# Second pair of expert weights loaded during the last projection, expert rows scattered by index

## The chip, the cores and the metric

The kernel runs on one core of a Trainium2 chip. The metric is the device time of one execution in microseconds; the text compares medians of several runs. The profile is of one execution, and its times count from the start of its span.

## The reference

The program is one layer of a streaming encoder for 640 tokens: 512 of a prompt and 8 x 16 of running requests, with the same weights. Two kinds of self-attention, a memory cross-attention and a mixture of experts follow each other, each added to the residual stream. The part that the change concerns is the mixture of experts on the normed rows `x` (640 x 1024, float32):

```
g_idx  = argmax(x @ w_group + b_group)                    # one of 4 groups
e      = (x @ w_erouter + b_erouter)[group g_idx]         # 8 experts of that group
top_p, top_i = top_k(softmax(e), 2)                       # two experts per token
gate   = g_p * top_p / sum(top_p)
out[t] = sum over the two: gate * ((silu(x @ w1[e]) * (x @ w3[e])) @ w2[e])
```

There are 32 experts; `w1` and `w3` are 1024 x 512, `w2` is 512 x 1024, so an expert has 6 MB and all of them 192 MB. 1280 (token, expert) rows are computed. The result is added to the stream, normed and written out.

## The kernel before

The program is written out by hand, in stages ("blocks") with a barrier of all engines at each end. Within a stage each engine has its own instruction list, and semaphores order them. SP issues the weight loads on its own queue; they run in the order of issue.

**Weights.** Up to the experts, weights and caches pass in chunks of 2 MB through `ring`, six places of 128 x 4096 floats. `load_chunks` (L187) issues a chunk once `used`, which TensorE raises, says that its place is free. Chunks 48 to 53 (`W_MOE`) are the six weight tiles of experts 0 and 1.

**The memory attention of the prompt** (`prompt_attention("mp", ...)`, L2295) loads three cache chunks while it runs. An earlier attention, `"dp"` (L2272), also has an argument `blank`: POOL clears a tile `zero`, and SP writes it over the last 20 of the 36 blocks of 128 rows of `ys`, the buffer for expert rows in HBM (L809), and waits for that write before its stage ends.

**The last projection** (`residual_block("rm", ...)`, L2300) goes through five tiles of 128 tokens. Each float32 factor is split into a high part (ACT, L209) and a rest (DVE, L214), three products are summed, DVE adds the result to `hN`, ACT norms the tile into `xs`, TensorE transposes it (L1470) and computes the router's logits (L1459). SP first loads the router and chunks 48 and 49. Then, tile by tile, it writes `hN` to `mixed_rows` (`hrows`) and `xs` to `ffn_rows` (L1444, L1446), and waits for all of them before the barrier.

**The expert stage** (`moe_block`, L1728). SP loads chunks 50 to 53. DVE computes the routing and from it a plan: experts in pairs, and for each pair as many blocks as its larger expert has times 64 rows. In a block of 128 rows, rows 0 to 63 belong to one expert of the pair and rows 64 to 127 to the other; what an expert lacks is padding. The first `FIXED` (2) experts keep their places, so that pair 0 is known to be experts 0 and 1; the other 30 are ranked by their number of rows, neighbours form pairs, and `R_PLACE` (L2364) puts the smallest pair first, then the largest, the second smallest, the second largest, and so on. DVE writes the plan (L2141 to L2145, which raises `planned`), then the list `idx` of tokens for each row of each block (L2148); padding has an index out of bounds, which the gather leaves out.

Weights of even pairs lie in `ring`, those of odd pairs in a second ring, `ring1`. After `planned`, SP loads pair 1 (`load(None, 1)`). For pair p + 2 it waits until the last block of pair p has finished its `w1` matmuls, loads the two `w1` tiles, waits in the same way for `w3` and `w2`, and loads those (L1829 to L1832).

A block goes so: POOL gathers its rows into `xg` (L1865), TensorE transposes them (L1924), DVE multiplies by the gain into `xT` (L2156), TensorE multiplies by `w1` and `w3` (L1943), ACT and DVE form `silu(.) * (.)` (L1991, L2165), TensorE transposes that (L1951), ACT copies it (L1995), TensorE multiplies by `w2` (L1960), DVE copies the result to `yb` (L2170, L2171). ACT stores all 128 rows of `yb` to the block's place in `ys` (L2000). POOL gathers the rows of block q + 1 when TensorE has transposed those of block q. DVE overwrites `yb` only when the store of the block before has landed. TensorE runs 45 warm-up matmuls (L273) between the lists and the first block.

When all stores have landed, ACT tells POOL, which fetches each token's two rows from `ys` in 10 indirect transfers (L1885); DVE adds them with their gates (L2195), the rows are normed (L2207) and stored (L133).

Of the kernel before, what the change touches and what calls it, by code (L numbers as in the profile page):

```python
# [55 lines left out]
FIXED = 2  # L56

Q_AHEAD = 3

# [17 lines left out]
def build(nc, a):  # L77
# [37 lines left out]
    with top:  # L115
# [71 lines left out]
        def load_chunks(sp, c0, c1):  # L187

            for c in range(c0, c1):
                assert parts(c)  # L190
                if c >= SLOTS:
                    sp.wait_ge(used, c - SLOTS + 1)
                for dst, src in parts(c):
                    sp.dma_start(dst, src).then_inc(landed[c % SLOTS], 16)

# [554 lines left out]
        def prompt_attention(tag, kind, qX, kX, vN, out, pb=None, pt=None, lamcol=None, chunk_range=None, blank=None,  # L750
# [25 lines left out]
            with ExitStack() as c:  # L776
# [24 lines left out]
                with nc.Block() as block:  # L801
# [11 lines left out]
                    if diff:  # L813
                        @block.gpsimd
                        def _(pool):
                            nc.gpsimd.memset(zero[:, :], 0.0).then_inc(bz, 1)

                            keys_stored(pool)
# [575 lines left out]
        def residual_block(tag, xT, hN, c0, chunk_range, gain, load=None, mem=None, rows=None,  # L1394
                           router=None, hrows=None, ahead=None):
# [9 lines left out]
            with ExitStack() as c:  # L1405
                xH = dual(c, tag + "xH", [P, KT, NTOK])
# [12 lines left out]
                h_kept = sem(c, tag + "hk") if rows is not None else None  # L1419
# [8 lines left out]
                with nc.Block() as block:  # L1428
                    @block.sync
                    def _(sp):  # L1430
# [10 lines left out]
                        if rows is not None:  # L1441
                            for t in range(T):
                                sp.wait_ge(ev, 2 * t + 2)
                                sp.dma_start(hrows[t * P:(t + 1) * P, :], hN[:, t, :]).then_inc(h_kept, 16)  # L1444
                                sp.wait_ge(scaled, nm + t + 1)
                                sp.dma_start(rows[t * P:(t + 1) * P, :], xs[:, (nm + t) % 2, :]).then_inc(  # L1446
                                    written[(nm + t) % 2], 16)
                        if rows is not None:
                            for i in range(2):
                                sp.wait_ge(written[i], 16 * ((T + 1 - i) // 2))  # L1450
                            sp.wait_ge(h_kept, 16 * T)

                    @block.tensor
                    def _(pe):
# [20 lines left out]
                        for g, (t, half) in enumerate(groups):  # L1475
# [5 lines left out]
                            for k in range(KT):  # L1481
# [4 lines left out]
                                ins = products(ps[g % NBANKS][:, :], xH[:, k, t * P:(t + 1) * P], xT[:, k, t * P:(t + 1) * P],  # L1486
# [14 lines left out]
                    def _(act):  # L1501
# [4 lines left out]
                        for n in range(nj):  # L1506
                            t = n - nm + 1
                            if 0 < t < T:
                                split.high(act, xH[:, :, t * P:(t + 1) * P], xT[:, :, t * P:(t + 1) * P])
# [15 lines left out]
                            nc.scalar.activation(xs[:, n % 2, :], source(n), ACT.Copy, scale=rs[:, n:n + 1]).then_inc(scaled, 1)  # L1525
                            if nm and n == nm:
                                act.wait_ge(read, nm)
                                for k in (0, KT // 2):
                                    mem[4].high(act, mem[3][:, k:k + KT // 2, :], mem[1][:, k:k + KT // 2, :])

                    @block.vector
                    def _(dve):
# [23 lines left out]
                        for g, (t, half) in enumerate(groups):  # L1556
                            if half == 0 and t + 1 < T:
                                o = (t + 1) * P
                                split.low(dve, xH[:, :, o:o + P], xT[:, :, o:o + P])
# [14 lines left out]
                        read_out(nj - 1)  # L1574

# [152 lines left out]
        def moe_block(xs, ys, hrows):  # L1728
# [3 lines left out]
            with ExitStack() as c:  # L1732
# [3 lines left out]
                ring1 = sb(c, "ring1", [P, 6, 4096])  # L1736
                landed1 = [sem(c, f"landed1_{j}") for j in range(6)]
                xg = sb(c, "xg", [P, D])
                idx = sb(c, "idx", [P, NBLK + 1], U32)
                ix = sb(c, "ix", [P, 2], U32)  # L1740
# [9 lines left out]
                hh = sg  # L1750

# [6 lines left out]
                def scratch(home, *shape):  # L1758
# [3 lines left out]
                    for x in shape:  # L1762
# [37 lines left out]
                 out_ready, out_stored, waited, all_stored) = (sem(c, "e_" + n) for n in (  # L1800
                     "copied", "gathered", "turned", "xT_ready", "w1_done", "w3_done", "silu_done", "hid_done",
                     "hid_turned", "hT_ready", "w2_done", "out_ready", "out_stored", "waited", "all_stored"))
# [4 lines left out]
                def w(j, t):  # L1807
                    if t:
                        return ring1[:, j, :].rearrange("p (k n) -> p k n", n=512 if j < 4 else 1024)
# [6 lines left out]
                with nc.Block() as block:  # L1816
                    @block.sync
                    def _(sp):
                        load_chunks(sp, W_MOE + 2, W_MOE + SLOTS)

                        def load(p, t):

                            end = None if p is None else sp.value_load(plan[0:1, bass.ds(p + NBLK, 1)], min_val=1, max_val=NBLK)
                            at = [ORDER + 2 + x if p is None else p * 2 + (ORDER + 4 + x) for x in range(2)]
                            experts = [sp.value_load(plan[0:1, bass.ds(o, 1) if p is not None else slice(o, o + 1)],
                                                     min_val=0, max_val=NE - 1) for o in at]
                            for j in range(6):
                                if j % 2 == 0 and end is not None:
# [6 lines left out]
                        load(None, 1)  # L1835
# [15 lines left out]
                    def _(pool):  # L1851
# [16 lines left out]

                        pool.wait_ge(idx_ready, 1)
# [113 lines left out]
                    def _(act):  # L1983
# [13 lines left out]
                        def store_rows(q):  # L1997

                            act.wait_ge(out_ready, q + 1)
# [395 lines left out]
```

## Time and profile before

| | us |
|---|---|
| median of three runs | 1321.17 (1320.55 to 1324.46) |
| the profiled execution | 1314.69 |
| its span | 1312.9 |
| TensorE (PE) busy | 1122.4 |
| PE loading weights (PEld) | 737.8 |
| VectorE (DVE) busy | 448.5 |
| ScalarE (ACT) busy | 312.9 |
| GpSimd (POOL) busy | 76.0 |

325.8 MB are moved in the span. [...] The trace has each float32 matmul of the experts twice, so that a block has 64 up matmuls, 32 for each of `w1` and `w3`. "SPq" is SP's issue queue: the duration beside it is that of issuing, and the transfers run after it. "DMA share" is the mean busy share of the core's 16 transfer engines; a little over 1 is full. "Idle before" in brackets is how long an engine stood before an instruction, and what ended it.

### The profile page before, as it was taken

To read this page: it belongs to the slowest core of one execution; us is meant where nothing else is said; L and a number is where in the kernel's file an instruction comes from. 1 tells how busy PE (TensorE), PEld (TensorE's weight loads), DVE (VectorE), ACT (ScalarE), POOL (GpSimd) and SP (SyncE) were. 2 spreads that over 40 slices of the span, in tenths; PEclk is the share of its full clock that TensorE was granted. 3 is DMA by queue.
4 is the path that set the end of the run, shared out by engine and by line. 5 is a ranking of instruction groups with operands and counts; after the bars stand their busy time and mean duration, and the time that the engine had idled before them with its cause. 6 is when DMAs were issued, how large, how long until landed. Compare 5 with 4: busy or idle time off the path is not lost. (4 is left out here: it accounts for less than half of the span.)

```text
span 1312.9 us, 16868 instructions
## 1 busy us (share of the span) xinstructions
PE 1122.4 (85%) x6470; PEld 737.8 (56%) x6471; DVE 448.5 (34%) x1031; ACT 312.9 (24%) x720; POOL 76.0 (6%) x109
## 2 busy tenths in 40 slices
PE   5999989998787989899899939999999987787870
PEld 4977557777466867798668835444444432223220
DVE  5432644534766354603454251101111010000106
ACT  7121644202466343303344200000000000000002
POOL 3110002000000000000000001000000000000003
PEclk9999999999989989899999959999999999889995
DMA  8213322235906025415074169999999999999986
GB/s 280 73 58 142 132 75 76 73 113 202 399 16 230 1 87 209 161 64 192 1 268 187 80 272 396 429 426 429 401 416 428 429 428 429 426 428 427 429 360 254
DMA packets 73276, 325.80 MB, mean 248 GB/s; under 512 B 17233, under 2 KB 18018, under 8 KB 60930
## 3 DMA queue, kind: packets, MB, share of 16 engines
q1 hardware_dynamic: 64082, 299.81, 56.9%
q0 software_dynamic: 5104, 13.15, 2.7%
q10 hardware_dynamic: 4032, 12.06, 2.3%
q8 instruction: 38, 0.62, 0.2%
q14 instruction: 20, 0.16, 0.0%
HBM read 294.52 MB, written 35.15 MB: 251 GB/s over the span
## 5 line engine op out<-in xcount | busy, mean ns | idle before, releaser
L1943 PE MATMUL bank<-ring,xT 128*64 128x512 f32 x1152 | 265.7, 618 | 39.1 <-DMA ring<-in_w 37.5
L1943 PEld LDWEIGHTS bank<-ring,xT 128*64 128x64 f32 x1152 | 97.3, 143 | 204.8 <-issue 184.3
L1960 PE MATMUL bank<-ring,hT 128*64 128x512 f32 x576 | 127.6, 594 | 16.2 <-ACT hT L1995 14.0
L2165 DVE TENSOR_TENSOR sg<-bank,sg 128x512 f32<-128x512 f32 x18 | 12.5, 692 | 281.3 <-PE bank L1943 281.3
L1960 PEld LDWEIGHTS bank<-ring,hT 128*64 128x64 f32 x576 | 47.6, 137 | 83.7 <-issue 83.7
L214 DVE TENSOR_TENSOR ring_r<-ring,ring_r 128x512 fp32r<-128x512 f32 x128 | 80.2, 688 | 20.9 <-ACT ring_r L209 20.6
L255 PE MATMUL bank<-ring_r,nH_r 128*128 128x512 f32 x200 | 80.6, 403 | 0.3 <-PE bank L257 0.3
L257 PE MATMUL bank<-ring_r,nT_r 128*128 128x512 f32 x200 | 79.0, 395 | 0.0
L256 PE MATMUL bank<-ring_r,nH_r 128*128 128x512 f32 x200 | 78.9, 395 | 0.0
L209 ACT CAST ring_r<-ring 128x512 fp32r<-128x512 f32 x128 | 70.1, 619 | 22.0 <-PEq L1638 14.2
L1991 ACT ACTIVATE sg<-bank 128x512 f32<-128x512 f32 x18 | 10.7, 597 | 259.3 <-PE bank L1943 259.3
L257 PE MATMUL bank<-ring_r,mixT_r 128*128 128x512 f32 x160 | 63.3, 396 | 0.0
L273 PE MATMUL bank<-ident 128*128 128x128 f32 x338 | 48.3, 307 | 11.4 <-PEq L1589 5.2
L2170 DVE COPY yb<-bank 128x512 f32<-128x512 f32 x18 | 12.5, 692 | 132.0 <-PE bank L1960 132.0
L273 PEld LDWEIGHTS bank<-ident 128*128 128x128 f32 x338 | 46.2, 221 | 13.5 <-issue 13.4
L1995 ACT COPY hT<-bank 128x512 f32<-128x512 f32 x18 | 10.5, 585 | 177.8 <-PE bank L1951 177.8
L257 PEld LDWEIGHTS bank<-ring_r,nT_r 128*128 128x128 f32 x200 | 37.5, 188 | 9.3
L255 PEld LDWEIGHTS bank<-ring_r,nH_r 128*128 128x128 f32 x200 | 37.6, 188 | 8.8 <-issue 0.5
L256 PEld LDWEIGHTS bank<-ring_r,nH_r 128*128 128x128 f32 x200 | 37.6, 188 | 8.3
L1079 PE MATMUL bank<-ident,ring 128*128 128x128 f32 x256 | 34.7, 288 | 7.6 <-PEq L801 7.6
L255 PE MATMUL bank<-qnH_r,ring_r 128*128 128x320 f32 x128 | 39.8, 311 | 0.3 <-PE bank L257 0.3
L256 PE MATMUL bank<-mixT_r,ring_r 128*128 128x320 f32 x128 | 39.5, 309 | 0.0
(401 smaller groups left out, 1789.5 us busy)
## 6 DMA issues: line engine op xcount, KB each, us to landing
ring<-in_w SPq DMA_DIRECT2D x96, 2048.0 KB, 31.1
ring<-in_w_in SPq DMA_DIRECT2D x6, 2048.0 KB, 11.3
expert_rows<-dpzero SPq DMA_DIRECT2D x1, 10240.0 KB, 39.6
expert_rows<-yb ACTq DMA_DIRECT2D x18, 512.0 KB, 10.3
ring<-in_cache_mem_k SPq DMA_DIRECT2D x8, 1024.0 KB, 6.0
ring<-in_cache_mem_v SPq DMA_DIRECT2D x8, 1024.0 KB, 8.2
ring<-in_cache_fox_k SPq DMA_DIRECT2D x8, 512.0 KB, 6.5
ring<-in_cache_fox_v SPq DMA_DIRECT2D x8, 512.0 KB, 7.8
```

The lines of the kernel that those rows point to most:

```text
L209: nc.scalar.copy(r32(dst), src).then_inc(self.high_done, 1)
L214: nc.vector.tensor_tensor(r32(x), x, r32(high), ALU.subtract).then_inc(self.low_done, 1)
L255: nc.tensor.matmul(out, r32(xh), r32(yh), start=first, stop=False)
L256: nc.tensor.matmul(out, r32(xh), r32(yl), start=False, stop=False)
L257: return nc.tensor.matmul(out, r32(xl), r32(yh), start=False, stop=last)
L273: nc.tensor.matmul(bank[:, 0:P], ident[:, :], ident[:, :], start=True, stop=True)
L1079: ins = nc.tensor.transpose(bank(b, g)[:, jj * PAST + k * P:jj * PAST + (k + 1) * P], cached(b, 0)[:, k, (2 * g + jj) * P:(2 * g + jj + 1) ...
L1943: ins = nc.tensor.matmul(ps[2 + i][64 * x:64 * x + 64, :], xT[:, k, 64 * x:64 * x + 64], w(2 * i + x, t)[:, k, :], start=k == 0, stop=k == ...
L1960: ins = nc.tensor.matmul(ps[5 + half][64 * x:64 * x + 64, :], hT[:, k, 64 * x:64 * x + 64], w(4 + x, t)[:, k, half * 512:(half + 1) * 512] ...
L1991: nc.scalar.activation(sg[:, :], ps[2][:, :], ACT.Silu).then_inc(silu_done, 1)
L2165: nc.vector.tensor_tensor(hh[:, :], ps[3][:, :], sg[:, :], ALU.mult).then_inc(hid_done, 1)
L2170: nc.vector.tensor_copy(yb[:, 0:512], ps[5][:, :])
```

## The change

Four edits belong together. `FIXED` is 4, so that pair 1 is always experts 2 and 3. `ring1` lies at the end of SBUF and can be filled before the expert stage: three of its six tiles at the start of the last projection, the other three at the start of the expert stage; chunks 50 to 53 are issued inside the last projection as well. The buffer of high parts is cut to two tiles, and ACT, not SP, stores the tiles. The rows of `yb` are scattered by POOL through a list `to`, in which padding is out of bounds, so that it is not written; the gather for block q + 1 is issued ahead of the store of block q. All blocks of `ys` are now cleared beforehand, the first 16 in the prompt's memory attention. DVE writes the plan earlier in its list.

```diff
-FIXED = 2
+FIXED = 4
+SECOND_EARLY = 3
...
+        ring1_at = (nc.sbuf_usable_end - SLOTS * 16384) // 32 * 32
+        ring1 = nc.alloc_sbuf_tensor_at("ring1", [P, SLOTS, 4096], F32, offset=ring1_at)
+        def place1(j):
+            return ring1[:, (j + 3) % SLOTS, :].rearrange("p (k n) -> p k n", n=512 if j < 4 else 1024)
+        def load_second(sp, j0, j1):
+            for j in range(j0, j1):
+                src = a["w1" if j < 2 else "w3" if j < 4 else "w2"][0, 2 + j % 2]
+                sp.dma_start(place1(j), src.rearrange("(p k) n -> p k n", p=P)).then_inc(landed1[j], 16)
...
-                    if diff:
+                    if blank is not None:
                         @block.gpsimd
                         def _(pool):
                             nc.gpsimd.memset(zero[:, :], 0.0).then_inc(bz, 1)
...
-                xH = dual(c, tag + "xH", [P, KT, NTOK])
+                xH = dual(c, tag + "xH", [P, KT, 2 * P])
...
                         load_chunks(sp, *chunk_range)
-                        if rows is not None:
-                            for t in range(T):
-                                sp.wait_ge(ev, 2 * t + 2)
-                                sp.dma_start(hrows[...], hN[:, t, :]).then_inc(h_kept, 16)
-                                sp.wait_ge(scaled, nm + t + 1)
-                                sp.dma_start(rows[...], xs[:, (nm + t) % 2, :]).then_inc(written[...], 16)
...
+                        if begin is not None:
+                            begin(sp)                                  # load_second(sp, 0, SECOND_EARLY)
+                            load_chunks(sp, chunk_range[1], W_MOE + SLOTS)
...
                             nc.scalar.activation(xs[:, n % 2, :], source(n), ACT.Copy, ...).then_inc(scaled, 1)
+                            if rows is not None:
+                                act.wait_ge(scaled, n + 1)
+                                act.dma_start(rows[n * P:(n + 1) * P, :], xs[:, n % 2, :]).then_inc(written[n % 2], 16)
+                                act.dma_start(hrows[n * P:(n + 1) * P, :], hN[:, n, :]).then_inc(h_kept[n // (T - 1)], 16)
...
 # moe_block, SP
-                        load_chunks(sp, W_MOE + 2, W_MOE + SLOTS)
+                        for i in range(2):
+                            sp.wait_ge(written[i], 16 * ((T + 1 - i) // 2))
+                        sp.wait_ge(h_kept[1], 16)
+                        load_second(sp, SECOND_EARLY, 6)
...
                         sp.wait_ge(planned, 1)
-                        load(None, 1)
...
 # moe_block, POOL
+                        def store_rows(q):
+                            pool.wait_ge(out_ready, q + 1)
+                            nc.gpsimd.tensor_copy(ix[:, 1:2], to[:, bass.ds(q - 1, 1)]).then_inc(copied_to, 1)
+                            pool.wait_ge(copied_to, q)
+                            pool.sem_inc(waited, 1)
+                            pool.indirect_dma_start(out=ys, out_offset=bass.IndirectOffsetOnAxis(ap=ix[:, 1:2], axis=0),
+                                                    in_=yb[:, :], in_offset=None, bounds_check=last_row,
+                                                    oob_is_err=False).then_inc(out_stored, 16)
...
+                        pool.wait_ge(to_ready, 1)
                         n = count_of_blocks(pool)
+                        pool.wait_ge(turned, 1)
+                        gather(1, idx[:, 1:2])
                         with pool.Fori(1, n) as q:
-                            pool.wait_ge(turned, q)
-                            gather(q, idx[:, bass.ds(q, 1)])
-                        pool.wait_ge(turned, n)
-                        gather(n, idx[:, bass.ds(n, 1)])
+                            pool.wait_ge(turned, q + 1)
+                            gather(q + 1, idx[:, bass.ds(q + 1, 1)])
+                            store_rows(q)
+                        store_rows(n)
...
-                        pool.wait_ge(all_stored, 1)
+                        pool.wait_ge(out_stored, n * 16)
...
 # moe_block, ACT
-                            act.wait_ge(out_ready, q + 1)
-                            act.dma_start(ys[bass.ds(q * P - P, P), :], yb[:, :]).then_inc(out_stored, 16)
...
 # moe_block, DVE: the five plan instructions move ahead of the row lists; behind idx:
+                        link(v.tensor_scalar(eq[:, 1], eq[:, 0], float(2 * NTOK), float(NSLOT), ALU.is_equal, ALU.mult))
+                        link(v.scalar_tensor_tensor(out=eq[:, 2], in0=route[:, R_BLOCK:R_BLOCK + NBLK], scalar=float(P),
+                                                    in1=eq[:, 1], op0=ALU.mult, op1=ALU.add))
+                        v.tensor_scalar(to[:, :], eq[:, 2], route[:, R_P:R_P + 1], None, ALU.add).then_inc(to_ready, 1)
...
-                prompt_attention("mp", "mem", qT, mkT, mvN, nT, chunk_range=(39, 42))
+                prompt_attention("mp", "mem", qT, mkT, mvN, nT, chunk_range=(39, 42), blank=ys[0:PAIRS * P, :])
```

## Rows read from the trace of the kernel before

**Rows 1.** Stretches: length, busy time by engine, granted clock, DMA share, GB/s.

```profile
686.00:765.00 79.00, 75.88 (x379) 64.27 (x378) 28.01 (x48) 24.95 (x39) 0.00 (x0) 0.93 0.32 122
...
800.00:950.00 150.00, 142.75 (x689) 61.16 (x691) 20.91 (x32) 8.38 (x13) 8.37 (x14) 1.00 1.00 425
...
1060.00:1270.00 210.00, 166.40 (x724) 63.78 (x724) 21.57 (x33) 8.27 (x14) 7.17 (x12) 0.93 1.01 427
```

**Rows 2.** Costliest group of the page, then TensorE's waits from 1058 to 1272.

```profile
L1943 PE MATMUL bank<-ring,xT 128*64 128x512 f32 x1152 | 265.7, 618 | 39.1 <-DMA ring<-in_w 37.5
...
PE bank L1943 <- DMA ring<-in_w: 37.5, 14, 4.4
```

**Rows 3.** Timeline of TensorE: start, duration, line, operation; first, twelfth, last block.

```profile
803.14 13.95 PE L1943 MATMUL bank<-ring,xT 128*64 128x512 f32 x64 [1.56 <-DVE xT L2156]
...
1060.22 7.09 PE L1943 MATMUL bank<-ring,xT 128*64 128x512 f32 x32 [0.29 <-DMA ring<-in_w]
...
1270.43 7.09 PE L1960 MATMUL bank<-ring,hT 128*64 128x512 f32 x32 [1.07 <-DMA ring<-in_w]
```

**Rows 4.** Timeline of SP's issues: pair 1, then first loads of pairs 2, 3, 4, 6.

```profile
788.35 3.93 SPq L1831 DMA_DIRECT2D ring<-in_w  x6
...
810.41 0.90 SPq L1831 DMA_DIRECT2D ring<-in_w  x2
...
833.71 0.99 SPq L1831 DMA_DIRECT2D ring<-in_w  x2
...
880.34 0.87 SPq L1831 DMA_DIRECT2D ring<-in_w  x2
...
950.35 0.87 SPq L1831 DMA_DIRECT2D ring<-in_w  x2
```

**Rows 5.** One microsecond of the expert stage, columns as in Rows 1.

```profile
950.00:951.00 1.00, 1.00 (x8) 0.49 (x6) 0.00 (x0) 0.60 (x1) 0.00 (x0) 1.00 0.19 78
```

**Rows 6.** Transfer queues from 951 to 1269: packets, MB, share of the engines.

```profile
q1 hardware_dynamic: 8796, 126.46, 93.6%
q10 hardware_dynamic: 1584, 5.77, 4.4%
q0 software_dynamic: 1584, 3.26, 2.6%
```

**Rows 7.** Timeline, all engines: the last store and the first fetch.

```profile
1279.03 0.34 ACTq L2000 DMA_DIRECT2D expert_rows<-yb  x1
1282.00 0.99 POOL L1885 DMA_INDIRECT ring<-expert_rows,slots  x1 [41.78 <-ACTq L2012]
```

**Rows 8.** Timeline of POOL for a gather; landing of fetches (L1885), then of gathers.

```profile
801.75 0.19 POOL L1861 COPY ix<-idx 128x1 uint32 x1 [11.79 <-PE bank L1924]
802.78 1.03 POOL L1865 DMA_INDIRECT xg<-ffn_rows,ix  x1 [0.84 <-POOL ix L1861]
...
DMA to landing us min/median/max: 4.5/5.9/7.1
...
DMA to landing us min/median/max: 9.8/10.5/11.5
```

**Rows 9.** Timeline from the plan to the first transpose.

```profile
786.35 0.15 DVE L2141 CAST plan<-yb 1x16 int32<-1x16 f32 x1
...
787.08 12.68 PE L273 MATMUL bank<-ident 128*128 128x128 f32 x90
...
800.41 1.16 PE L1924 MATMUL bank<-ident,xg 128*128 128x128 f32 x8 [0.66 <-DMA xg<-ffn_rows,ix]
```

**Rows 10.** Timeline of TensorE at the end of the last projection.

```profile
752.12 1.07 PE L1470 MATMUL bank<-ident,rmxs 128*128 128x128 f32 x8
...
761.36 3.63 PE L1459 MATMUL bank<-router,mixT 128*128 128x36 f32 x16 [1.38 <-DVE mixT L1544]
```

**Rows 11.** Last issue and copy of the memory attention; transfers 320 to 362, 600 to 620.

```profile
603.55 0.51 SPq L194 DMA_DIRECT2D ring<-in_cache_mem_v  x1
...
640.62 0.69 DVE L952 COPY mixT<-bank 128x512 f32<-128x512 f32 x1 [1.09 <-PE bank L879]
...
DMA packets 5467, 16.27 MB, mean 387 GB/s; under 512 B 103, under 2 KB 103, under 8 KB 5463
...
q1 hardware_dynamic: 1632, 6.29, 81.8%
```

More of the change, by code:

```diff
@@ L816, in _ @@
                             nc.gpsimd.memset(zero[:, :], 0.0).then_inc(bz, 1)
-                            keys_stored(pool)
+                            if diff:
+                                keys_stored(pool)
                     @block.tensor
@@ L1394, in residual_block @@
         def residual_block(tag, xT, hN, c0, chunk_range, gain, load=None, mem=None, rows=None,
-                           router=None, hrows=None, ahead=None):
+                           router=None, hrows=None, ahead=None, begin=None):
             nm = 2 if mem is not None else 0
@@ L1418, in residual_block @@
                 written = [sem(c, f"{tag}wr{i}") for i in range(2)] if rows is not None else None
-                h_kept = sem(c, tag + "hk") if rows is not None else None
+                h_kept = [sem(c, f"{tag}hk{i}") for i in range(2)] if rows is not None else None
                 groups = [(t, half) for t in range(T) for half in range(2)]
@@ L1529, in _ @@
                                     mem[4].high(act, mem[3][:, k:k + KT // 2, :], mem[1][:, k:k + KT // 2, :])
+                        if rows is not None:
+                            act.wait_ge(h_kept[0], 16 * (T - 1))
+                            act.wait_ge(written[1], 16 * (T // 2))
                     @block.vector
@@ L1558, in _ @@
                                 o = (t + 1) * P
-                                split.low(dve, xH[:, :, o:o + P], xT[:, :, o:o + P])
+                                split.low(dve, xH[:, :, o % (2 * P):o % (2 * P) + P], xT[:, :, o:o + P])
                             dve.wait_ge(mm, g + 1)
@@ L1574, in _ @@
                         read_out(nj - 1)
+            return written, h_kept
         def memory_block(mT, mH, split, mkT, mvN, nT, nH, q_split):
@@ L1735, in moe_block @@
                 plan = sb(c, "plan", [1, BOUNDS + PAIRS + 1], I32)
-                ring1 = sb(c, "ring1", [P, 6, 4096])
-                landed1 = [sem(c, f"landed1_{j}") for j in range(6)]
                 xg = sb(c, "xg", [P, D])
                 idx = sb(c, "idx", [P, NBLK + 1], U32)
+                to = sb(c, "to", [P, NBLK], U32)
                 ix = sb(c, "ix", [P, 2], U32)
@@ L1818, in _ @@
                     def _(sp):
-                        load_chunks(sp, W_MOE + 2, W_MOE + SLOTS)
+                        for i in range(2):
+                            sp.wait_ge(written[i], 16 * ((T + 1 - i) // 2))
+                        sp.wait_ge(h_kept[1], 16)
+                        load_second(sp, SECOND_EARLY, 6)
                         def load(p, t):
[L1823 to L1826, printed above, removed]
+                            end = sp.value_load(plan[0:1, bass.ds(p + NBLK, 1)], min_val=1, max_val=NBLK)
+                            experts = [sp.value_load(plan[0:1, bass.ds(p * 2 + (ORDER + 4 + x), 1)], min_val=0, max_val=NE - 1)
+                                       for x in range(2)]
                             for j in range(6):
-                                if j % 2 == 0 and end is not None:
+                                if j % 2 == 0:
                                     sp.wait_ge((w1_done, w3_done, w2_done)[j // 2], end)
@@ L1867, in gather @@
                                                     bounds_check=bound, oob_is_err=False).then_inc(gathered, 16)
+                        for i in range(2):
+                            pool.wait_ge(written[i], 16 * ((T + 1 - i) // 2))
+                        def store_rows(q):
[6 more added lines that the diff above has]
+                                                    oob_is_err=False).then_inc(out_stored, 16)
                         pool.wait_ge(idx_ready, 1)
@@ L2299, in build, with begin @@
                 router = sb(c2, "router", [P, KT, NG + NE])
-                residual_block("rm", nT, hN, W_MO, (48, 50), 3, rows=xs, router=router, hrows=hrows,
-                               ahead=rm_ahead)
-        moe_block(xs, ys, hrows)
+                landed1 += [sem(top, f"landed1_{j}") for j in range(SLOTS)]
+                def begin(sp):
+                    load_second(sp, 0, SECOND_EARLY)
+                written, h_kept = residual_block("rm", nT, hN, W_MO, (48, 50), 3, rows=xs, router=router, hrows=hrows,
+                                                 ahead=rm_ahead, begin=begin)
+        moe_block(xs, ys, hrows, ring1, landed1, written, h_kept)
 _INS = ["x_prompt", "x_sample", "cache_fox_k", "cache_fox_v", "cache_fox_logf", "cache_diff_k", "cache_diff_v",
```

38 lines of the change are left out of this document (15 added, 23 removed).

## The prediction

> **What bounds the kernel now.** I read the stages first (busy time by stretch), then what the matmuls wait for, then the load issues of SP, because the change moves loads and stores. The transfer engines are full from 800 us to 1270 us, so the expert stage looks bound by its 15 pairs of streamed weights [rows 1]. That is half of it. All 37.5 us in which the up matmuls (L1943) wait for weights lie after 1058 us [rows 2]. Before that TensorE is the slower side: from 803.14 to 1060.22, less the 0.29 of its first wait, are 11 blocks, 23.34 us each [rows 3]. So in the first part the stream must sooner or later wait for TensorE, since a pair of weights can land only in the places that the pair two before it has given back. SP's issues show when: a pair's first loads go out 7.27 us after the last block of the pair two before it starts (810.41 against 803.14), and pair 6's go out at 950.35 [rows 3, 4]. Block 6 starts at 803.14 + 6 x 23.34 = 943.2, and 943.2 + 7.27 = 950.4: SP was waiting for that block. In that very microsecond the transfer engines are at 0.19 [rows 5]. It is the last such place; behind it come 10 pairs, 60 loads, without a pause, until the last down matmuls start at 1270.43 [rows 3], 32.0 us a pair.
>
> So the end is: the last block that the stream waits for, plus the pairs behind it, plus the tail. What is loaded sooner ahead of 950 us cannot shorten that by itself.
>
> **Blocks.** FIXED goes from 2 to 4, so that experts 2 and 3 are known before the routing. Fixed pairs are not sorted. A pair takes one block per 64 rows of its larger expert. I ran the reference's own router over its inputs: four experts have more than 64 rows (2: 68, 4: 82, 7: 67, 8: 75; the next, 10, has 62; 1280 in all). Sorted, they share two pairs, at places 2 and 4: 18 blocks, as the trace has (1152 up matmuls, 64 a block [rows 2]), and from 833.71 to 880.34 SP waits two blocks for pair 2 [rows 4]. With expert 2 fixed beside expert 3 (39 rows), 4 and 8 still pair, but 7 goes with 10. Blocks per pair become 1, 2, 1, 2, 1, 2, then ten of 1: 19 in all.
>
> **The stream.** The loads of pairs 2, 3, 5 and 7 now wait for TensorE (blocks 0, 2, 5 and 8). Pair 5 is let go at 803.14 + 5 x 23.34 + 7.27 = 927.1, and 12 loads follow for pairs 5 and 6. A weight load holds the engines 4.96 us (93.6% of 318 us over 60 loads), and a block's gather and store 2.0 us more ((2.6% + 4.4%) of 318 us over 11 blocks) [rows 6]. These 12 loads with three blocks' rows end near 993, and pair 7 may start only at 803.14 + 8 x 23.34 + 7.27 = 997.1. That is the last wait: from there a pair takes some 31 us of transfers against 23.3 us of matmuls. So:
> - The last wait moves from 950.35 to 997.1: +46.8 us (two blocks).
> - 9 pairs are left behind it, not 10: -32.0 us.
> - Padding. Stores took 4.4% of 318 us, 14.0 us for 5.77 MB; gathers, which skip padding, 2.6%, 8.3 us for 3.26 MB [rows 6]. The scatter moves the rows that the gather moves, so I price it as one: (14.0 - 8.3) / 11 = 0.52 us a block, for 9 blocks -4.7 us. Bounds: 0, if scattered rows cost as much as the dense block; -5.5, if they cost the old store's price per byte over 10 blocks. The gather row is nearest.
>
> Together +10.1 us at the last down matmuls.
>
> **Tail.** The last store leaves ACT at 1279.03 and POOL's first fetch starts at 1282.00 [rows 7], 2.97 us. Now POOL copies the index and issues: in the gather 1.03 us pass from copy to issue, and 1.03 us go into the issue itself [rows 8]. An indirect fetch lands 4.5 to 7.1 us after its issue [rows 8]. So the fetches start at 1279.0 + 1.03 + 4.5 = 1284.6 in old time, +2.6; some 0.2 us are saved since POOL no longer waits for ACT: +2.4. Bounds: +1.0, if it lands as fast as the dense store; +5.2 with the slowest fetch.
>
> [...]
>
> **Start of block 0: 0 us.** The warm-up matmuls run from 787.08 for 12.68 us, to 799.76, and the first transpose starts at 800.41, held 0.66 us by the gather, which shared the engines with pair 1's loads [rows 9]. Now pair 1 is early and the gather lands sooner, but the warm-up still ends near 799.8: at most 0.7 us gained. Five plan instructions of 0.15 us or less, which lay beside TensorE's list matmuls, now stand ahead of them: up to 0.4 us lost as they overlap, 0.8 us one by one. The warm-up starts later by that. The three instructions that make the scatter list lie beside the gather.
>
> **Loads moved: 0 us.** Three of pair 1's six loads are issued in the last projection, where the transfer engines are at 0.32 [rows 1]. They go out once its weights have landed, and the rows now stored by ACT no longer stand behind loads on SP's queue. Pair 0's other four chunks leave when the projection's matmuls end instead of at the block change, and the remaining three behind them: 7 x 4.96 = 35 us from about 753, when the transposes end that stand ahead of TensorE's release of the places [rows 10], done near 789, ahead of need (pair 1's first block starts at 826.5). ACT's ten extra issues (two a tile) lie in its waits for the next tile; the stage's end is TensorE's router matmuls, 761.36 to 764.99 [rows 10], which wait for none of this. The halved buffer adds no wait: ACT already waits for the tile before last.
>
> **Blanking: 0 us.** In the prompt's memory attention SP now also writes 16 x 512 KB = 8.39 MB of zeros and the stage waits for it. SP is free at 604.06; the 6.29 MB of cache ahead of it hold the queue for 81.8% of the 20 us from 600, 16.4 us, so it is free near 618. The earlier blanking ran at 387 GB/s [rows 11]: 8.39 MB take 21.7 us, to 639.7. The stage's last copy ends at 641.31 [rows 11]. Cover 1.6 us; beyond it each us costs one.
>
> **Waits on POOL and DVE: 0 us.** The gather for the next block is issued ahead of the store, at the transpose, 16 us before the store is due. DVE's copy-out waits for the store of the block before; it has 23.34 us less 2 us, against 1.03 + 1.03 us and a landing of 7 to 11.5 us (the slowest gather [rows 8]).
>
> **Sum.** +10.1 + 2.4 = +12.5 us. The profiled execution has a span of 1312.9 us (1314.69 us in all), 6.5 us under the median of 1321.17 us. The change adds the same to either: 1325.4 us of span, 1333.7 us median. With the terms' bounds, +9.4 to +20.4: 1331 to 1342.
>
> **Rivals.**
> 1. Not slower: the block count stays 18. Place: pair 1 and the pair of expert 7. It decides where expert 2 has 64 rows or fewer, or expert 7 finds a partner above 64. Then the last wait stays block 6 for pair 6 at 950.4, with the same ten pairs behind: -0.52 x 10 + 2.4 = -2.8, 1318.4 us. For it: only the count of this input speaks against it. Chance 0.09, mostly read as no change.
> 2. Faster: the stream alone sets the end. It starts at 810.4 instead of 788.35 (+22.1), is six loads shorter (-32.0), and saves 18 x 0.52 = 9.4: with the tail -16.9, 1304.3 us. It decides where blocks are short enough that no load waits: pairs 2 to 6 end near 810 + 30 x 5.3 = 969, so 8 blocks and 7.27 us would have to fit between 803.1 and 969, 19.8 us a block. The rows say 23.34, and pair 6's wait speaks against it. Chance 0.06.
> 3. Slower than forecast: the scatter holds DVE's copy-out, or blanking outlasts its stage. With a landing some 12 us longer than the slowest gather each further us costs up to 19 us; blanking at half its old rate costs 20 us. 1342 to 1360. Nothing in the rows asks for it. Chance 0.07.
> 4. The early loads do not land early, because they stand behind others on SP: then pair 1's last loads end near 818 as today, still ahead of 826.5, and the time is the forecast's. No chance of its own.
>
> **How the numbers follow.** The forecast has 0.78, rivals 0.09, 0.06 and 0.07. Its own range is 1331 to 1342; to leave no more than 2 in 10 out I reach down to rival 1, 1317 to 1342. A run of this kernel tells 0.3%, 4 us, from no change (the three runs span 3.9 us). Faster: rival 2 and a third of rival 1, 0.09. Same: two thirds of rival 1 and the forecast's lowest cases, 0.11. Slower: the rest, 0.80.
>
> **What would show it.** 19 stores and 1216 up matmuls; pair 1's loads landed by 790; no weight wait on TensorE until about block 13; SP's issue for pair 7 at 997, with the transfer engines low just ahead; last down matmuls near 1280.5; the first fetch 5.4 us after the last copy-out. If there are 18 blocks, or the last pause of the stream is at 950, the forecast is wrong. If the pause is at 997 and the end is off, the price of the scatter or the tail is.

## The result, and the profile after

| | before | after |
|---|---|---|
| median | 1320.86 us (1320.14 to 1324.46, 4 runs) | 1333.3 us (1331.0 to 1335.3, 4 runs) |
| profiled execution | 1314.69 us, span 1312.9 | 1331.0 us, span 1329.1 |

The ratio is 1.0097, interval 1.0067 to 1.0127: slower, by 12.4 us in the medians. 1333.7 us was predicted.

The page of the changed kernel's profile settles the number of blocks. These are its rows of the up matmuls and of DVE's copy-out; behind the bar stand busy time, mean ns of one, idle time ahead and what ended it.

```profile
L1976 PE MATMUL bank<-ring,xT 128*64 128x512 f32 x1216 | 275.6, 610 | 30.6 <-DMA ring<-in_w 29.0
L2200 DVE COPY yb<-bank 128x512 f32<-128x512 f32 x19 | 13.1, 692 | 140.5 <-PE bank L1993 140.5
```

1216 up matmuls at 64 a block are 19 blocks, one more than before [rows 2]. All of the 29.0 us in which up matmuls wait for weights lie behind 1085 us. TensorE's waits from 800 to 1085 us, and then from 1085 to 1292 us (what waited, on what, us in total, times, longest):

```profile
PE bank L1993 <- ACT hT L2028: 10.5, 12, 0.9
PE bank L1976 <- DVE xT L2186: 1.6, 1, 1.6
...
PE bank L1976 <- DMA ring<-in_w: 29.0, 11, 4.0
PE bank L1993 <- DMA ring<-in_w: 5.2, 4, 2.0
```

Ahead of 1085 us TensorE never waits for weights; so there the stream waits for TensorE. TensorE's timeline of the changed kernel, with the warm-up, the first transpose, block 0, block 8, the first wait for weights (block 13) and the last down matmuls (those by `w2`):

```profile
790.14 12.90 PE L289 MATMUL bank<-ident 128*128 128x128 f32 x90
802.87 1.05 PE L1957 MATMUL bank<-ident,xg 128*128 128x128 f32 x8
805.49 13.95 PE L1976 MATMUL bank<-ring,xT 128*64 128x512 f32 x64 [1.56 <-DVE xT L2186]
...
992.12 13.93 PE L1976 MATMUL bank<-ring,xT 128*64 128x512 f32 x64
...
1117.63 7.09 PE L1976 MATMUL bank<-ring,xT 128*64 128x512 f32 x32 [1.81 <-DMA ring<-in_w]
...
1284.47 7.09 PE L1993 MATMUL bank<-ring,hT 128*64 128x512 f32 x32 [1.07 <-DMA ring<-in_w]
```

And SP's issues: pair 1's last three loads (the first three went out at 691 us), then the first loads of pairs 2, 3 and 7.

```profile
774.11 1.28 SPq L210 DMA_DIRECT2D ring<-in_w  x3
812.76 0.88 SPq L1850 DMA_DIRECT2D ring<-in_w  x2
859.36 0.87 SPq L1850 DMA_DIRECT2D ring<-in_w  x2
999.37 0.87 SPq L1850 DMA_DIRECT2D ring<-in_w  x2
```

Pair 2 goes out 7.27 us after block 0 begins, and pair 7 goes out 7.25 us after block 8 begins. The transfer engines say that this was a pause and not only a late issue. One microsecond each, columns as in [rows 1]:

```profile
998.00:999.00 1.00, 1.00 (x7) 0.35 (x5) 0.00 (x0) 0.00 (x0) 0.00 (x0) 1.00 0.00 0
999.00:1000.00 1.00, 1.00 (x8) 0.48 (x6) 0.00 (x0) 0.60 (x1) 0.00 (x0) 1.00 0.00 0
1000.00:1001.00 1.00, 1.00 (x8) 0.36 (x5) 0.00 (x0) 0.00 (x0) 0.00 (x0) 1.00 0.97 213
```

In the kernel before the pause stood at 950 us [rows 5]. It now stands at 999, with 9 pairs behind it instead of 10.

The profiled spans differ by 16.2 us, the medians by 12.4. Of the 16.2, 3.1 us arise ahead of 600 us, where of the change only the halved buffer of high parts is in use. Some 2.2 us of these lie in one place, the output projection ahead of the memory stage. First the kernel before, then the one after, in the same stretches:

```profile
415.00:420.00 5.00, 2.15 (x14) 1.92 (x15) 1.66 (x6) 3.49 (x8) 0.00 (x0) 1.00 0.61 249
420.00:425.00 5.00, 4.78 (x22) 3.60 (x21) 3.39 (x5) 1.57 (x2) 0.00 (x0) 1.00 0.00 0
```

```profile
415.00:420.00 5.00, 2.31 (x10) 2.21 (x11) 1.51 (x6) 3.50 (x8) 0.00 (x0) 0.67 0.56 226
420.00:425.00 5.00, 5.00 (x16) 3.96 (x15) 3.02 (x4) 1.42 (x2) 0.00 (x0) 0.64 0.00 0
```

The same work runs at a mean granted clock of 0.67 and 0.64 instead of 1.00. That is one execution against one, and it is not the change's doing: three kernels below with the changed kernel's code in this stage have 0.83 (dense store), 0.70 (doubles late) and 1.00 (doubles late, shorter warm-up) from 415 to 425 us, where it has 0.66. What the change did is therefore read from block 0 on, or from the medians.

### The profile page after: what moved, and what is told of

Its sections match the earlier page's. It is cut to its first block and busy times, and to the rows that moved or that the text cites. A ratio compares the mean times of both kernels' runs of the same rounds, so it can differ in the third digit from the quotient of the medians.

```text
span 1329.1 us, 17126 instructions
## 1 busy us (share of the span) xinstructions
PE 1143.5 (86%) x6578; PEld 750.0 (56%) x6579; DVE 452.1 (34%) x1039; ACT 314.6 (24%) x722; POOL 101.6 (8%) x150
## 5 line engine op out<-in xcount | busy, mean ns | idle before, releaser
L1976 PE MATMUL bank<-ring,xT 128*64 128x512 f32 x1216 | 275.6, 610 | 30.6 <-DMA ring<-in_w 29.0
L1976 PEld LDWEIGHTS bank<-ring,xT 128*64 128x64 f32 x1216 | 102.7, 141 | 200.2 <-issue 182.9
L1993 PE MATMUL bank<-ring,hT 128*64 128x512 f32 x608 | 134.7, 594 | 18.4 <-ACT hT L2028 13.2
L2195 DVE TENSOR_TENSOR sg<-bank,sg 128x512 f32<-128x512 f32 x19 | 13.1, 691 | 280.9 <-PE bank L1976 280.9
L2200 DVE COPY yb<-bank 128x512 f32<-128x512 f32 x19 | 13.1, 692 | 140.5 <-PE bank L1993 140.5
L289 PEld LDWEIGHTS bank<-ident 128*128 128x128 f32 x338 | 46.7, 223 | 13.4 <-issue 13.4
## 6 DMA issues: line engine op xcount, KB each, us to landing
expert_rows<-mpzero SPq DMA_DIRECT2D x1, 8192.0 KB, 35.7
```

The source lines that it names most:

```text
L289: nc.tensor.matmul(bank[:, 0:P], ident[:, :], ident[:, :], start=True, stop=True)
L1976: ins = nc.tensor.matmul(ps[2 + i][64 * x:64 * x + 64, :], xT[:, k, 64 * x:64 * x + 64], w(2 * i + x, t)[:, k, :], start=k == 0, stop=k == ...
L1993: ins = nc.tensor.matmul(ps[5 + half][64 * x:64 * x + 64, :], hT[:, k, 64 * x:64 * x + 64], w(4 + x, t)[:, k, half * 512:(half + 1) * 512] ...
```

## The experiments

The theory: the end is the last place at which the weight stream waits for TensorE (the last stop), plus the pairs behind it at some 32 us each, plus the tail. FIXED = 4 costs 12 us because it moves that place two blocks later for only one pair fewer. Pairs with two blocks are called double; places in the order count from 0. The rivals: the scatter and its queue cost the time; the early loads do; or the extra block costs it as matmul time, wherever it stands.

### Undo one part at a time

FIXED back at 2, with scatter, order of gather and store, and the earlier loads of pair 0 as changed:

```
-FIXED = 4
+FIXED = 2
...
+ first = [sp.value_load(plan[0:1, ORDER + 2 + x:ORDER + 3 + x], ...) for x in range(2)]   # pair 1, behind the plan
- load_second(sp, 0, SECOND_EARLY)
```

> The changed kernel with two fixed experts as before and pair 1 loaded after the plan; the scatter, the earlier chunks of pair 0 and the blanking stay. 18 blocks. Theory (last stop): the last wait is again pair 6 behind block 6, with ten pairs behind it; against the kernel before only the padding (-3 us) and the tail (+2 us) are left: 1320 us, no change from before. Rival (the scatter and its queue are the cost): 1333 us.

Measured: 1319.32 us, 0.9983 (0.9966 to 1.0001) of the kernel before, measured beside it (1321.21). So all of the loss goes with FIXED; the scatter and the rest are worth -1.9 us, within what can be told from nothing.

FIXED stays 4, but all of pair 1's loads are issued behind the plan:

```
- load_second(sp, SECOND_EARLY, 6)
+ load_second(sp, 0, 6)          # behind wait_ge(planned, 1)
- load_second(sp, 0, SECOND_EARLY)
```

> The changed kernel with all six loads of pair 1 issued after the plan, as before the change; the four fixed experts, 19 blocks and all else stay. Theory (last stop): the stream waits for the same blocks (pair 7 behind block 8), so the early loads are worth nothing but up to 1 us at the first gather: 1333 to 1335 us. Rival (the early loads pay for part of the extra block, since the stream gets 22 us ahead): 1350 to 1356 us.

Measured: 1333.15 us, 1.0101 (1.0085 to 1.0117). Without the early loads it takes the same time as with them. The stop for pair 7 covers them:

```profile
997.54 0.87 SPq L1849 DMA_DIRECT2D ring<-in_w  x2
...
1284.21 7.09 PE L1993 MATMUL bank<-ring,hT 128*64 128x512 f32 x32 [0.91 <-ACT hT L2028]
```

The dense store by ACT back in place of the scatter:

```
- pool.indirect_dma_start(out=ys, out_offset=..., in_=yb[:, :], ...).then_inc(out_stored, 16)
+ act.dma_start(ys[bass.ds(q * P - P, P), :], yb[:, :]).then_inc(out_stored, 16)
...
```

> The changed kernel with the stores of before: ACT writes all 128 rows of each block, padding too, and POOL only gathers. Theory (last stop): the padding comes back into the stream behind the last stop, 9 blocks of 0.33 us as measured in the changed kernel, +3 us, and the tail is 2.1 us shorter: 1334 us. Rival (the scatter on POOL is what made the kernel slower): 1321 to 1325 us.

Measured: 1333.91 us, 1.012 (1.0094 to 1.0147; the kernel before beside it 1320.04). The ratio differs from the changed kernel's by less than the intervals, so the scatter does not show in the total. In its trace the last stop stands at 1000.30 us and the last down matmuls at 1288.55, 32.0 us a pair against the changed kernel's 31.7; from there to the end of the span it takes 43.2 us against 44.6, so the tail gives back 1.5 us of what the stream loses.

### Move the stop, and nothing else

The changed kernel with other experts in the fixed pair: expert 2 (68 rows) stands beside 7 (67), so 18 blocks again, with the double pair at place 1. (One DVE instruction more keeps the sort right.)

```
- src = a[...][0, 2 + j % 2]
+ src = a[...][0, (2, 7)[j % 2]]
...
+ home = [0, 1, 2, 7]            # experts that keep their places
...
```

> The changed kernel with experts 2 and 7 as the fixed pair 1 (in place of 2 and 3), so that the two experts just above 64 rows share their second block: 18 blocks, in the order 1, 2, 1, 2 and then fourteen... twelve of 1. The routing gets one more small DVE instruction. Theory (last stop): the last wait of the weight stream for TensorE is pair 5 behind block 5, at about 805.5 + 5 x 23.33 + 7.3 = 929.4 us, with 11 pairs of 31.7 us behind it: last down matmuls near 1278 us, 6 us sooner than in the changed kernel, 1327 us in all. Rival (the 19th block costs its own 23 us of matmuls): 1310 us. Rival (the scatter is the cost): 1333 us, no change.

Measured: 1325.08 us, 1.0038 (1.0024 to 1.0053). The stop is for pair 5, with 11 pairs behind it:

```profile
927.21 0.87 SPq L1850 DMA_DIRECT2D ring<-in_w  x2
...
1274.87 7.09 PE L1993 MATMUL bank<-ring,hT 128*64 128x512 f32 x32 [1.08 <-DMA ring<-in_w]
```

That is 31.6 us a pair, and block 0 starts at 803.35 in it. With 18 blocks, as many as the kernel before, it is still 4 us slower than that kernel, and one block fewer than in the changed kernel is worth 8 us and not the 23 us of its matmuls.

The test that parts the theory from "an extra block costs its matmuls": all 19 blocks stay, and only the places of the two sorted double pairs change, from 3 and 5 to 8 and 11, where TensorE has time to spare.

```
- at = R_PLACE + FIXED + 2 * min(2 * r + 1, 2 * (turns - 1 - r))
+ at = R_PLACE + FIXED + 2 * [6, 9, 13, 12, 11, 10, 8, 7, 5, 4, 3, 2, 1, 0][r]
```

> The changed kernel with the two sorted pairs of two blocks each put at places 8 and 11 in place of 3 and 5; still 19 blocks, same fixed pairs, same loads. Theory (last stop): the last wait is pair 3 behind block 2, at about 859.4 us, with 13 pairs of 31.7 us behind it: last down matmuls near 1271 us, 13 us sooner than in the changed kernel, 1320 us in all. The double blocks hide in the 8 us that each pair's transfers take longer than its matmuls. Rival (19 blocks cost their matmuls wherever they stand) and rival (scatter): 1333 us, no change.

Measured: 1320.38 us, 0.9997 (0.9984 to 1.0011). The same 19 blocks, with no byte fewer, take 13 us less. The last stop is now for pair 3:

```profile
859.75 0.87 SPq L1850 DMA_DIRECT2D ring<-in_w  x2
...
1273.61 7.09 PE L1993 MATMUL bank<-ring,hT 128*64 128x512 f32 x32 [0.88 <-ACT hT L2028]
```

13 pairs lie behind it, 31.8 us each. The rival of the extra matmuls falls: the block is free where it stands late.

### What the early loads allow: a shorter warm-up

In the kernel before, the first gather shares the engines with pair 1's six loads and lands 11.5 us after its issue, at about 800.4, and the warm-up of 12.68 us is about as long as that takes [rows 9]. In the changed kernel the loads are done at about 794, the gather lands 4.5 us after its issue at 792.06, and it does not hold the transpose. So the warm-up can be cut from 45 to 18 matmuls (the trace has each twice, x90 and x36).

```
- for _ in range(5):      # each 9 matmuls
+ for _ in range(2):
      warm_up(ps[7])
```

> The changed kernel with 18 warm-up matmuls in place of 45 ahead of the first block. In the changed kernel the first gather has landed near 796.1 us and the granted clock is up by 796, but the warm-ups run to 802.9. Theory (last stop): TensorE's blocks up to block 8 start some 6 us sooner, so the stream's last stop comes 6 us sooner and with it the end: 1327 us. Rival (the end is set by when the stream starts or by its bytes): 1333 us, no change. If the clock is not up yet when the blocks start, the gain is smaller.

Measured: 1328.43 us, 1.0077 (1.005 to 1.0104; the kernel before beside it 1320.04), 4.9 us less than the changed kernel by the medians. The ratios differ by only 0.002, and their intervals overlap, so the totals alone do not fix the gain. The trace does: block 0 starts 9.3 us behind the start of the warm-up instead of 15.4, and the last stop and the last down matmuls stand 6.3 us sooner than in the changed kernel:

```profile
993.07 0.87 SPq L1850 DMA_DIRECT2D ring<-in_w  x2
...
1278.18 7.09 PE L1993 MATMUL bank<-ring,hT 128*64 128x512 f32 x32 [1.09 <-DMA ring<-in_w]
```

The same edit in the kernel before:

> The kernel before with 18 warm-up matmuls in place of 45. Theory: there the first gather, issued behind pair 1's loads, holds the first transpose until 800.4 us anyway, so the first block cannot start sooner: 1321 us, no change; if the clock falls again while TensorE waits, a little slower. Rival (the shorter warm-up is worth 5 to 6 us by itself, without the early loads): 1315 us.

Measured: 1323.89 us, 1.0027 (1.0007 to 1.0047): no gain, rather a loss. Its transpose waits for the gather, and the granted clock falls (TensorE's timeline, then stretches, columns as in [rows 1]):

```profile
802.01 1.97 PE L1924 MATMUL bank<-ident,xg 128*128 128x128 f32 x8 [6.80 <-DMA xg<-ffn_rows,ix]
...
798.00:802.00 4.00, 0.00 (x0) 0.00 (x0) 0.00 (x0) 0.00 (x0) 0.00 (x0) 0.79 1.00 421
802.00:806.00 4.00, 2.43 (x10) 1.87 (x12) 1.29 (x2) 0.00 (x0) 1.01 (x2) 0.50 1.01 434
806.00:810.00 4.00, 4.00 (x12) 1.09 (x10) 0.00 (x0) 0.00 (x0) 0.20 (x1) 0.50 0.99 425
```

TensorE did nothing for 6.80 us; from 802 to 810 us it is granted 0.50, and the transpose's eight matmuls take 1.97 us instead of the 1.16 us of [rows 9].

Both edits together, late double pairs and 18 warm-up matmuls:

> Both: the sorted double pairs at places 8 and 11 and 18 warm-up matmuls. Theory (last stop): the stop is pair 3 behind block 2 and moves with the first block, so the two gains add: 1320 - 6 = 1314 us. Rival (with the double pairs late the stream never stops, and its bytes set the end): 1320 us as with late pairs alone.

Measured: 1314.68 us, 0.9962 (0.9947 to 0.9977). They add up: it is 5.7 us less than with the late pairs alone, and here the two intervals lie apart.

### How far the rule carries

In this kernel pair 0 (experts 0 and 1, one block) and pair 1 (2 and 3, two blocks) change places, otherwise it is the one just above:

```
- e = 2 * ((c - W_MOE) // 6) + j % 2        # pair 0, loaded first
+ e = 2 + j % 2
- src = a[...][0, 2 + j % 2]                # pair 1
+ src = a[...][0, j % 2]
...
+ cst[:, R_P + 2] = np.where(i < FIXED, (i + 2) % FIXED, FIXED)
```

> As the last one, with the two fixed pairs exchanged: pair 0 is experts 2 and 3 (two blocks), pair 1 experts 0 and 1 (one block). Same 19 blocks, same bytes. Theory (last stop): the stop is now pair 2 behind block 1, at 23.3 + 7.3 us after the first block, with 14 pairs of 31.7 us behind it, in place of 46.7 + 7.3 us and 13 pairs: 8.4 us sooner, 1306 us. Rival (bytes, or the count of blocks): 1314 us, no change.

Measured: 1321.68 us, 1.0013 (0.9996 to 1.0029): 7.0 us slower than without the swap, where 8 us faster was expected. The expectation has the sign of its own sum wrong. With the swap the last stop is for pair 2, behind block 1: 23.34 + 7.27 = 30.6 us from block 0, and 14 pairs follow, 30.6 + 14 x 31.7 = 474.4. Without it the last stop is for pair 3, behind block 2: 46.68 + 7.27 = 54.0 us, and 13 pairs follow, 54.0 + 13 x 31.7 = 466.1. The rule gives 8.3 us slower. The stop is where it should be, 30.57 us behind block 0 at 796.22:

```profile
826.79 0.89 SPq L1850 DMA_DIRECT2D ring<-in_w  x2
...
1270.16 7.09 PE L1993 MATMUL bank<-ring,hT 128*64 128x512 f32 x32 [1.03 <-DMA ring<-in_w]
```

A stop one pair earlier is worth only the blocks between them: one block (23.3 us) gained against one pair (31.7 us) more behind it is a loss, two blocks (46.7 us) against one pair a gain.

Then the fixed pairs take experts with 64 rows or fewer alone (0, 1, 3 and 5; this choice fits this input's counts). 2 and 7 pair with 4 and 8, 18 blocks in all, both double pairs late, 18 warm-up matmuls:

```
- src = a[...][0, 2 + j % 2]
+ src = a[...][0, (3, 5)[j % 2]]
...
+ home = [0, 1, 3, 5]
```

> The changed kernel with 18 warm-up matmuls, the sorted double pairs at places 8 and 11, and experts 0, 1, 3 and 5 as the fixed ones, all with at most 64 rows in this input: 18 blocks, both fixed pairs of one block. It is chosen by the counts of this input. Theory (last stop): the only stop of the stream is pair 2 behind block 0, 7.3 us after the first block's start near 796.2 us, with 14 pairs of 31.6 us behind it: last down matmuls near 804.5 + 442.4 + 1 = 1248 us, 16 us sooner than with the late double pairs and experts 2 and 3 fixed: 1298 us. Rival (the last kernel was already bound by the stream's bytes alone): 1310 to 1315 us.

Measured: 1299.82 us (1299.15 to 1301.07), 0.984 (0.9811 to 0.987), less than both kernels. The only stop left is the first one, 7.27 us behind block 0 (the trace lacks eight of block 0's 64 up matmuls):

```profile
800.16 12.24 PE L1976 MATMUL bank<-ring,xT 128*64 128x512 f32 x56 [1.56 <-DVE xT L2187]
...
807.43 0.88 SPq L1850 DMA_DIRECT2D ring<-in_w  x2
...
1253.46 7.09 PE L1993 MATMUL bank<-ring,hT 128*64 128x512 f32 x32 [0.88 <-ACT hT L2028]
```

Last, the same kernel with pair 1's loads behind the plan:

> The last kernel (fixed experts 0, 1, 3 and 5, 18 warm-ups, double pairs late) with all six loads of pair 1 issued after the plan. Theory (last stop): with one block in each fixed pair no later stop covers the early part, so now the early loads count: the stream starts near 781.5 us with 15 pairs of 31.6 us, last weights near 1256 us against 1247 us, 9 us later: 1309 us. Rival (early loads are worth nothing in any order, as with experts 2 and 3 fixed): 1300 us.

Measured: 1310.16 us, 0.9935 (0.9917 to 0.9953; the kernel before beside it 1319.86). That is 10.3 us more by the medians (12.4 us with the kernel before beside each taken off). The early loads, worth nothing in the changed kernel, count here.

```profile
782.84 3.63 SPq L210 DMA_DIRECT2D ring<-in_w  x6
...
803.20 1.97 PE L1957 MATMUL bank<-ident,xg 128*128 128x128 f32 x8 [6.40 <-DMA xg<-ffn_rows,ix]
...
816.74 0.88 SPq L1849 DMA_DIRECT2D ring<-in_w  x2
...
1262.65 7.09 PE L1993 MATMUL bank<-ring,hT 128*64 128x512 f32 x32 [0.88 <-ACT hT L2028]
```

The expected time came out, but the way there is only in part the expected one, in which the stream runs from 782.8 us without a stop. It still stops for pair 2 behind block 0, at 816.74. The transfer engines there (columns as in [rows 1]):

```profile
814.00:816.00 2.00, 2.00 (x12) 0.62 (x10) 0.00 (x0) 0.00 (x0) 0.00 (x0) 1.00 0.71 291
816.00:818.00 2.00, 2.00 (x12) 0.67 (x10) 0.00 (x0) 1.35 (x2) 0.00 (x0) 1.00 0.62 123
818.00:820.00 2.00, 2.00 (x12) 0.72 (x10) 0.00 (x0) 0.53 (x1) 0.00 (x0) 1.00 0.57 221
```

Without the early loads the gather shares the engines with six loads again (DMA share 1.00 from 786 to 803.2 us), holds the transpose by 6.40 us, and block 0 starts at a granted clock of 0.50, at 806.74 instead of 800.16. So the last stop comes 9.3 us later than with the early loads (816.74 against 807.43), and the last down matmuls come 9.2 us later. The pause costs some 2.2 us of full transfers, an estimate from the three shares above; the other 7 us or so would be there without a stop. What the early loads are worth beside a warm-up as long as the gather needs, no run shows.

### One rule for all of them

Times from block 0's start, in us: the last stop of the stream (SP's issue), the pairs behind it, stop + pairs x 31.7, and the last down matmuls as measured.

| kernel | stop | pairs | by the rule | measured |
|---|---|---|---|---|
| before | 147.2 | 10 | 464.2 | 467.3 |
| before, 18 warm-ups | 149.7 | 10 | 466.7 | 470.0 |
| after | 193.9 | 9 | 479.2 | 479.0 |
| FIXED = 2 | 149.0 | 10 | 466.0 | 466.1 |
| pair 1 loaded late | 193.8 | 9 | 479.1 | 480.5 |
| dense store | 193.9 | 9 | 479.2 | 482.1 |
| 2 and 7 in pair 1 | 123.9 | 11 | 472.6 | 471.5 |
| 18 warm-ups | 193.9 | 9 | 479.2 | 479.0 |
| doubles late | 53.9 | 13 | 466.0 | 467.7 |
| doubles late, 18 warm-ups | 53.9 | 13 | 466.0 | 467.9 |
| pairs 0 and 1 swapped | 30.6 | 14 | 474.4 | 473.9 |
| single fixed pairs | 7.3 | 14 | 451.1 | 453.3 |
| the same, pair 1 loaded late | 10.0 | 14 | 453.8 | 455.9 |

The price a pair was fitted to the scatter kernels (31.6 to 31.9), which the rule meets within 2.3 us. With the dense store it is 32.0, which is the miss of some 3 us in three rows (both kernels before, and the dense store).

## Why the prediction was right, step by step

**Blocks and stream: right, and the mechanism shown.** 19 blocks; the last stop is pair 7 behind block 8. It was put at 997.1; with block 0 2.35 us later in the profiled execution that is 999.5, and 999.37 was read. Nine pairs are behind it. The first weight wait of TensorE is in block 13, as forecast. Putting the double pairs late moved the stop and took the 13 us with it; FIXED = 2 did the same.

**Padding: too large.** -4.7 us was taken. From stop to last down matmuls 285.1 us pass; nine pairs at before's 32.0 us are 288.1, so the runs give 3.0 us, 0.33 us a block instead of 0.52. With the dense store back the same stretch takes 288.25 us, and the other two 19-block runs with scatter and the same stop take 286.7 and 285.1: 1.6 to 3.1 us. The queues from 1000 to 1283 us (packets, MB, share of the engines):

```profile
q1 hardware_dynamic: 8146, 114.73, 95.5%
...
q0 software_dynamic: 2880, 5.55, 5.1%
```

By these rows gather and scatter together hold the engines 14.4 us for ten blocks, 1.44 us each against the 2.0 us of [rows 6]: 0.56 us less, a little more than the step assumed. So the price of the scatter on the engines was right, and what was wrong is that it all reaches the end. Where the other 2 us go the runs do not settle.

**Tail: a little large.** The copy-out, the scatter and the first fetch of the changed kernel:

```profile
1292.21 0.68 DVE L2201 COPY yb<-bank 128x512 f32<-128x512 f32 x1
1294.06 1.00 POOL L1895 DMA_INDIRECT expert_rows<-yb,ix  x1 [0.82 <-POOL ix L1892]
1298.10 1.03 POOL L1918 DMA_INDIRECT ring<-expert_rows,slots  x1 [3.05 <-DMA expert_rows<-yb,ix]
```

From the last down matmuls to the first fetch 13.63 us pass, before 11.57 [rows 3, 7]: +2.06 us, +2.4 was taken. The last scatter lands sooner than the quickest fetch (4.5 us [rows 8]): over all 19 the landing is 3.2, 10.2 and 11.0 us (least, middle, most), and the least is that of engines with nothing else to do (DMA share 0.00 from 1292 to 1294 us, ahead of the last scatter). No run shows the 0.2 us that the step took off for POOL's wait on ACT; what the runs show is the two stretches as a whole.

**Start of block 0: right within a microsecond.** Set against the 3.1 us that the profiled execution had lost ahead of the experts, block 0 starts 0.7 us earlier. The gather holds the transpose no more, which was the 0.7 us allowed for; the plan instructions moved ahead of the warm-up cost nothing that can be seen.

**Loads moved: right in worth, wrong in one detail.** Pair 1 had landed by about 794 us, not 790 (warm-up, columns as in [rows 1]):

```profile
794.00:796.00 2.00, 2.00 (x13) 2.00 (x13) 0.00 (x0) 0.00 (x0) 0.00 (x0) 0.60 0.46 143
796.00:798.00 2.00, 2.00 (x21) 2.00 (x20) 0.00 (x0) 0.00 (x0) 0.00 (x0) 1.00 0.01 2
```

SP stood 6.1 us at a wait for a store that the step had not listed, ahead of the last three loads:

```profile
SPq L1838 <- DMA mixed_rows<-hN: 6.1, 1, 6.1
```

It cost nothing, as pair 1's first block starts only 23.3 us behind block 0.

**Blanking: nothing, as said.** SP writes the zeros at 607.22 us, the transfers have landed by 642.9 us (35.7 us from issue to landing), and the stage's last copy starts at 643.71, the 3.09 us later that the stage had begun (3.08).

**The rivals.** 18 blocks: it needed another fixed pair, as the runs show. The stream alone: the kernel with single fixed pairs, where one stop is left, comes near this case, at 1299.8 us. Scatter holding DVE: DVE's waits from 800 to 1293 us name TensorE alone.

**Median.** The sum was +12.5; the medians give +12.4. That is closer than the steps were: padding saved 1.7 us less, block 0 came 0.7 us sooner, the tail grew 0.3 us less, which makes +13.2; the spans less the 3.1 us ahead of 600 us give 16.2 - 3.1 = 13.1. Against a spread of 4.3 us among the four runs the two agree; that the medians meet the sum within 0.1 us is luck. By its bounds as stated, the lower end of the prediction's sum is +9.6 and not +9.4, which leaves 1331 us as it is.

## What to carry to other kernels

Where a double-buffered stream feeds an engine that is at first the slower side, find the last place where the stream waits for it: the end is that place plus what is still to be streamed. What is saved ahead of it counts only as far as it moves that place: the shorter warm-up did, the early loads of the changed kernel did not. Put the heavy items behind that place, where the engine has time to spare, and expect a load issued earlier to pay only when no later stop covers it, or when it lets the engine reach the last stop sooner. A change that fixes part of an order that was sorted can undo the sorting: count the items with the real input before forecasting.

## What the runs showed of the hardware

- In 6.80 us without matmuls the granted clock of TensorE fell from 1.00 (795.2 to 800 us) to 0.50, and it was still there from 806 to 810 us, with matmuls all the while (the kernel before with 18 warm-ups). In 6.40 us it fell from 1.00 (797 to 802 us) to 0.50 too (single fixed pairs, pair 1 loaded late).
- The granted clock differed between executions in a stage with the same code: 0.66 (changed kernel), 0.70 (doubles late), 0.83 (dense store) and 1.00 (doubles late, 18 warm-ups) from 415 to 425 us. Between 0.66 there and the 1.00 of the kernel before lie some 2.2 us of time: the same two matmuls, at 414.42 and 425.60 us in the kernel before, start 13.42 us apart instead of 11.18.
- A scatter of a block's rows from SBUF landed after 3.2 us where the engines were idle ahead of it (DMA share 0.00) and after 10.2 us (middle of 19) beside the weight stream; the gathers of the changed kernel were alike, 3.4 us at the least and 10.3 in the middle.
- The core moved 425 GB/s from 800 to 950 us and 427 from 1060 to 1270 with dense stores [rows 1], and 425 from 1000 to 1283 us with scattered ones (the changed kernel).
- SP's loads landed in the order of issue: pair 1's six in the kernel before after 8.8 us (the first) to 30.4 us (the last).
